# The first four up units of a fused two-block kernel multiply x before it is normalised; scale and shift are applied in PSUM

## The edit

The first four up units multiply x times the per-channel scale, without the per-token inverse root and without the shift. x reaches them tile by tile as the residual is added. When the inverse root is known, VectorE multiplies the four PSUM banks by it, and ScalarE adds a bias per output channel, which TensorE computes as w_up times the shift in thin matmuls. From the fifth unit on the units multiply the normalised h, as before. Two of the first units and two of the later ones lie in extra tiles (`w_more`), so that weights are split earlier in GpSimd's order. The first four pairs now take all eight banks, and the loop begins with the seventh pair. The squares of x are summed over channels in four column groups of one bank, in place of matmuls that spread the sum to all partitions, and the inverse is taken on a 128 x 4 tile and spread by TensorE. GpSimd makes two of the low parts of h in place of four. The diff, cut to its core:

```diff
-        ("up", 44, 2, [columns(a["w_up"], 0), columns(a["w_up"], FF)]),
+        ("out_s", 4, 1, quarters(a["w_out"], 4 * P)),
+        ("up_0", 1, 1, columns(a["w_up"], 0)), ("out_g_0", 1, 1, quarters(a["w_out"], 0)),
+        ("up_1", 1, 1, columns(a["w_up"], FF)), ("out_g_1", 3, 1, quarters(a["w_out"], 0, 1)),
+        ("up_2", 42, 2, [columns(a["w_up"], P), columns(a["w_up"], FF + P)]),
...
+    FIRST["up"] = FIRST["up_2"] - 2
+    OUT_G = [FIRST["out_g_0"]] + [FIRST["out_g_1"] + i for i in range(3)]
+    UP = [FIRST["up_0"], FIRST["up_1"]] + [FIRST["up"] + i for i in range(2, 44)]
+    def unit_place(u):
+        if u in UP[0:2] + UP[4:6]:
+            more = w_more[UP.index(u) % 2]
+            return more[:, 0, :], more[:, 1, :]
+        slot = 1 if u == OUT_G[0] else u % 2
+        return w_hi[:, slot, :], w_lo[:, slot, :]
+    def place_free(u):
+        if u in UP[0:2]:
+            return S("outputs_mm"), 2
+        if u in OUT_G:
+            return S("units_done"), FIRST["out_s"] + 3 + OUT_G.index(u)
+        return S("units_done"), FIRST["up"] + {2: -1, 3: 0, 4: 1, 5: 2, 6: 3, 7: 4}[UP.index(u)]
...
+    GROUPED = 3
+    squares_in_groups = (norm_sq[:, 0, :], norm_sq[:, 1, :], norm_acc[:, :], norm_root[:, :])
...
+    LOW_BY_POOL = [1, 3]
+    LOW_BY_DVE = [m for m in range(KT) if m not in LOW_BY_POOL]
...
+        def split_placed(u):
+            split(u, u % 4, 16 * (u // 4 + 1), unit_place(u))
         for u in range(4):
             split(u, u, 16)
-        stream(4, FIRST["up"] + 2)
+        stream(4, UP[0])
+        for u in range(UP[0], UP[4]):
+            split_placed(u)
         residual_odd()
+        split_placed(UP[4])
+        split_placed(UP[5])
         low_odd()
-        stream(FIRST["up"] + 2, UNITS)
+        split_placed(UP[6])
+        split_placed(UP[7])
+        stream(UP[8], UNITS)
...
+        def sum_group(g):
+            pe.wait_ge(S("norm_squared"), KT * GROUPED + 4 * g + 4)
+            for i in range(4):
+                mm = nc.tensor.matmul(ps[32 * i:32 * i + 32, 7, :], const("mean").broadcast_to([P, 32]), squares_in_groups[i],
+                                      start=(g == 0), stop=(g == 1), skip_group_check=True)
+            mm.then_inc(S("group_sums"), 1)
+        def sum_groups():
+            pe.wait_ge(S("group_sums"), 3)
+            for t in range(BLOCKS):
+                mm = nc.tensor.matmul(ps[:, 7, t:t + 1], norm_acc[:, t * P:(t + 1) * P], const("pick"), start=True, stop=True)
+            mm.then_inc(S("norm_ss"), 1)
...
+        def bias(n):
+            hi, lo = unit_place(UP[n])
+            wait_unit(UP[n])
+            for k in range(KT):
+                for part, w in enumerate((hi, lo)):
+                    mm = nc.tensor.matmul(ps[:, 3, 2 * n:2 * n + 2], w[:, k * P:(k + 1) * P], shift_parts[:, k, :],
+                                          start=(k == 0 and part == 0), stop=(k == KT - 1 and part == 1))
+            if n == 3:
+                mm.then_inc(S("bias_stage"), 1)
+        def up_part(n, k, bank):
+            hi, lo = unit_place(UP[n])
+            mm = triple(ps[:, bank, :], hi[:, k * P:(k + 1) * P], lo[:, k * P:(k + 1) * P], h_hi[:, k, :], h_lo[:, k, :],
+                        k == 0, k == KT - 1)
+            if k == KT - 1:
+                mm.then_inc(S("units_done"), 1)
+        pe.wait_ge(S("bias_stage"), 2)
+        bias(0)
         spread(2, T, "rinv_spread")
-        sum_tiles(3, (S("rinv_ready"), 3))
+        for n in range(1, 4):
+            bias(n)
+        for at in range(KT + 2):
+            if at < KT:
+                pe.wait_ge(*h_done(2, at))
+                up_part(0, at, 0)
+                up_part(1, at, 1)
+            if at == 4:
+                pe.wait_ge(S("rinv_ready"), 3)
+                sum_group(0)
+            elif at == KT - 1:
+                sum_group(1)
+            if at == 2:
+                pe.wait_ge(S("bias_stage"), 4)
+            if at >= 2:
+                up_part(2, at - 2, 2)
+                up_part(3, at - 2, 3)
+            if at == KT - 1:
+                sum_groups()
+            elif at == KT:
+                spread(3, T, "rinv_ready")
         def ffn(i, up, down, modulation, between):
             base, f = FT * i, FIRST[up]
             if i == 1:
                 pe.wait_ge(*x_done(2, 3))
-            for mm in two_units(f, modulation, (0, 1)):
-                mm.then_inc(S("units_done"), 1)
-            for r in (2, 3):
-                if i == 1:
+                for mm in two_units(f, modulation, (0, 1)):
+                    mm.then_inc(S("units_done"), 1)
+                for r in (2, 3):
                     if r == 2:
                         sum_squares(6, T)
                     else:
                         spread(6, T, "rinv_spread")
-                wait_unit(f + r)
-                channels(ps[:, r, :], (f + r) % 2, h_hi, h_lo).then_inc(S("units_done"), 1)
-            with pe.Fori(1, FT // 2) as turn:
+                    wait_unit(f + r)
+                    channels(ps[:, r, :], (f + r) % 2, h_hi, h_lo).then_inc(S("units_done"), 1)
+            else:
+                for n in (4, 5):
+                    wait_unit(UP[n])
+                for k in range(KT):
+                    pe.wait_ge(*h_done(3, k))
+                    up_part(4, k, 4)
+                    up_part(5, k, 5)
+                for n in (6, 7):
+                    wait_unit(UP[n])
+                    if n == 7:
+                        pe.wait_ge(S("first_scaled"), 4)
+                    channels(ps[:, n, :], UP[n] % 2, h_hi, h_lo).then_inc(S("units_done"), 1)
+                for r in range(4):
+                    wait_unit(UP[8 + r])
+                    pe.wait_ge(S("taps_done" if r % 2 == 0 else "gated"), 1 + r // 2)
+                    channels(ps[:, r, :], UP[8 + r] % 2, h_hi, h_lo).then_inc(S("units_done"), 1)
+            with pe.Fori(3 if i == 0 else 1, FT // 2) as turn:
...
+            if k == GROUPED:
+                if m >= 4:
+                    act.wait_ge(S("group_sums"), 1)
+                dst = squares_in_groups[m % 4]
...
+            if i == 3 and m == KT - 1:
+                act.wait_ge(S("units_done"), FIRST["up"] + 4)
             activate(dst[:, m, :], normed(m)[:, 0:n], ACT.Identity, bias=shift(m)).then_inc(S("h_hi_ready"), 1)
...
+        act.wait_ge(S("mod_ready"), 2)
+        activate(shift_parts[:, :, 0], mod[:, 24:32, 0], ACT.Copy).then_inc(S("bias_stage"), 1)
         act.wait_ge(S("y_ready"), 8)
-        post_squares(2, lambda m: act.wait_ge(*out_ready(m)), mo, lambda m: MIX_BANKS[m])
+        post_squares(2, lambda m: act.wait_ge(*out_ready(m)), KEPT + 1, lambda m: MIX_BANKS[m])
         copy_rinv(2, norm_rinv[:, :])
-
-        def modulate(k, i, shift, residual):
-
-            for m in range(KT):
-                square(k, m, lambda m: xT[:, m, :], lambda m: act.wait_ge(*x_done(residual, m)))
-            root(k)
-            for m in range(KT):
-                shifted(i, m, h_hi, shift)
-
-        modulate(3, 2, lambda m: mod[:, 24 + m, 0:1], 0)
-
-        def ffn_pair(i, up, j, s, n):
+        for m in range(KT):
+            act.wait_ge(*x_done(0, m))
+            activate(h_hi[:, m, :], xT[:, m, :], ACT.Copy, scale=scale_in[:, 2, m:m + 1]).then_inc(S("h_hi_ready"), 1)
+            square(GROUPED, m, lambda m: xT[:, m, :], lambda m: None)
+        act.wait_ge(S("group_sums"), 2)
+        activate(norm_acc[:, :], ps[:, 7, :], ACT.Copy).then_inc(S("group_sums"), 1)
+        root(GROUPED)
+        for m in range(KT):
+            shifted(3, m, h_hi, lambda m: mod[:, 24 + m, 0:1])
+        for r in range(4):
+            act.wait_ge(S("first_scaled"), r + 1)
+            activate(ps[:, r, :], ps[:, r, :], ACT.Identity, bias=up_bias[:, r:r + 1]).then_inc(S("first_biased"), 1)
...
+        def plain_low(i, m, gain):
+            dve.wait_ge(S("h_hi_ready"), KT * i + m + 1)
+            vec.scalar_tensor_tensor(h_lo[:, m, :], xT[:, m, :], gain(m), h_hi[:, m, :].bitcast(F32),
+                                     ALU.mult, ALU.subtract).then_inc(S("h_ready"), 1)
+        def bias_sum():
+            dve.wait_ge(S("bias_stage"), 3)
+            parts = ps[:, 3, 0:8].rearrange("p (n i) -> p n i", i=2)
+            vec.tensor_reduce(up_bias[:, :], parts, AX.X, ALU.add).then_inc(S("bias_stage"), 1)
+        def gated_residual():
+            invert(2)
+            dve.wait_ge(S("rinv_ready"), 3)
+            dve.wait_ge(*h_done(1, KT - 2))
+            dve.wait_ge(*h_done(1, KT - 1))
+            for m in range(KT):
+                if m >= 2:
+                    dve.wait_ge(*x_done(0, m - 2))
+                src = mo2[:, m, :] if m <= KEPT else ps[:, MIX_BANKS[m], :]
+                vec.scalar_tensor_tensor(norm_t[:, m % 2, :], src, gate_out[:, 0, m:m + 1], norm_rinv[:, :],
+                                         ALU.mult, ALU.mult).then_inc(S("branch_normed"), 1)
+                if m % 2 == 0:
```

(122 more changed lines are left out.)

90 lines of the change are left out of this document (28 added, 62 removed).

## What the kernel has to compute

```python
def first_block(...):
    ...
    x = x + gt1 * rmsnorm(yx @ w_out[i], g_post_mix[i])

    hx = modulate(rmsnorm(x, g_pre_ffn[i]), sh2, sc2)      # h * (1 + scale) + shift
    x = x + gt2 * rmsnorm(conv_ffn(hx, rows, GRID_W, w_up[i], w_cf[i], b_cf[i], w_down[i]), g_post_ffn[i])

def conv_ffn(h, rows, width, w_up, w_cf, b_cf, w_down):
    u, gate = jnp.split(h @ w_up, 2, axis=-1)               # 2 x 2816 columns
    u = dwconv_grid(u, w_cf, b_cf, rows, width)             # 3 x 3 taps, depthwise
    return (jax.nn.silu(u) * gate) @ w_down
```

## Baseline

| | before |
|---|---|
| time, median of 3 runs | 1464.11 us (1462.46 to 1471.2) |
| the profiled execution: its time | 1459.95 us |
| the profiled execution: its span | 1458.1 us |
| TensorE matmuls busy | 1382.9 us, 95% |
| VectorE busy | 891.7 us, 61% |
| ScalarE busy | 398.1 us, 27% |
| GpSimd busy | 837.2 us, 57% |
| mean TensorE clock granted | 0.975 of full speed |
| TensorE's share of the chain that ended last | 83% |

### Profiler output for the unedited kernel

How to read it: one execution, slowest core, us unless ns; L and a number is a source line. 1 busy time by engine, 2 the same in 40 slices (tenths; PEclk the granted TensorE clock), 3 DMA queues, 4 the chain that set the end, 5 groups by cost and what they waited for, 6 DMA issues and landing times.

```text
span 1458.1 us, 19719 instructions
## 1 busy us (share of the span) xinstructions
PE 1382.9 (95%) x6923; PEld 1115.3 (76%) x6923; DVE 891.7 (61%) x1274; ACT 398.1 (27%) x757; POOL 837.2 (57%) x651
## 2 busy tenths in 40 slices
PE   5898889989699999999999999999799999999998
PEld 4676768878378888888877888767588888888887
DVE  5676488763666666674018789745675888887000
ACT  3431223332422222211013202355423233232000
POOL 1233334425466666667775677432267777777664
PEclk9889999989899999999999999999999999999999
DMA  9356222212123333345332232211032333333332
GB/s 354 128 187 216 59 58 49 68 44 64 39 80 93 101 100 89 100 128 172 94 111 61 85 101 87 73 56 47 26 98 85 96 101 101 87 100 93 91 94 83
DMA packets 224459, 142.05 MB, mean 97 GB/s; under 512 B 5611, under 2 KB 211088, under 8 KB 224400
## 3 DMA queue, kind: packets, MB, share of 16 engines
q1 hardware_dynamic: 221333, 136.45, 31.2%
q10 hardware_dynamic: 3067, 4.78, 1.0%
HBM read 139.12 MB, written 2.10 MB: 97 GB/s over the span
## 4 chain that ended last, share of the span: by engine, by line
PE 83%; DVE 8%; issue 4%; ACT 2%; POOL 2%; DMA 0%; POOLq 0%; SPq 0%; DVEq 0%; ACTq 0%
PE ps L553 25%; PE ps L554 24%; PE ps L555 24%; PE ps L845 2%; DVE norm_acc L1698 1%; POOL w_lo L516 1%; PE ps L1088 1%; PE ps L1104 1%; PE ps L1117 1%; DVE SS L1991 1%; ACT h_hi L1198 1%; PE ps L639 1%; DVE xT L2162 1%; POOL w_hi L513 1%; DVE h_lo L1719 1%
## 5 line engine op out<-in xcount | busy, mean ns | idle before, releaser
L516 POOL TENSOR_TENSOR w_lo<-raw,w_hi 128x1024 fp32r<-128x1024 f32 x213 | 535.1, 2512 | 17.8
L553 PE MATMUL ps<-h_hi,w_hi 128*128 128x512 f32 x1064 | 427.3, 402 | 12.7 <-DVE h_lo L1719 7.1
L554 PE MATMUL ps<-h_lo,w_hi 128*128 128x512 f32 x1064 | 418.9, 394 | 0.0
L555 PE MATMUL ps<-h_hi,w_lo 128*128 128x512 f32 x1064 | 418.7, 394 | 0.0
L512 POOL TENSOR_TENSOR w_hi<-raw,cst 128x16 fp32r<-128x16 f32 x213 | 63.3, 297 | 573.6 <-PE ps L555 515.4
L553 PEld LDWEIGHTS ps<-h_hi,w_hi 128*128 128x128 f32 x1064 | 202.2, 190 | 65.9 <-issue 18.8
L555 PEld LDWEIGHTS ps<-h_hi,w_lo 128*128 128x128 f32 x1064 | 202.4, 190 | 43.5
L554 PEld LDWEIGHTS ps<-h_lo,w_hi 128*128 128x128 f32 x1064 | 202.7, 190 | 39.7
L513 POOL TENSOR_SCALAR w_hi<-raw 128x1008 fp32r<-128x1008 f32 x213 | 232.8, 1093 | 0.0
L2080 DVE SCALAR_TENSOR_TENSOR f_acc<-ps,par,f_acc 128x441 f32<-128x441 f32 (+2 forms) x176 | 122.3, 695 | 50.3 <-ACT f_acc L1198 27.9
L553 PE MATMUL ps<-f_hi,w_hi 128*128 128x512 f32 x352 | 138.4, 393 | 0.5 <-POOL w_lo L516 0.5
(11 more groups left out here) (301 smaller groups left out, 1944.3 us busy)
## 6 DMA issues: line engine op xcount, KB each, us to landing
raw<-in_w_up SPq DMA_DIRECT2D x88, 512.0 KB, 3.7
raw<-in_w_in SPq DMA_DIRECT2D x59, 512.0 KB, 3.7
raw<-in_w_down SPq DMA_DIRECT2D x32, 512.0 KB, 3.7
ada_first<-in_w_ada SPq DMA_DIRECT2D x8, 1024.0 KB, 10.2
raw<-in_w_out SPq DMA_DIRECT2D x16, 512.0 KB, 3.6
v_tok<-in_w_ada SPq DMA_DIRECT2D x14, 512.0 KB, 6.1
raw<-in_w_down SPq DMA_DIRECT2D x16, 384.0 KB, 3.3
ada<-in_w_ada SPq DMA_DIRECT2D x10, 512.0 KB, 5.4
```

What stands on the lines that cost most here:

```text
L516: pool.tensor_tensor(w_lo[:, slot % 2, :], raw[:, slot, :], w_hi[:, slot % 2, :].bitcast(F32), ALU.subtract).then_inc(S("lo_split"), 1)
L553: nc.tensor.matmul(dst, lhs_hi, rhs_hi, start=first, stop=False)
L554: nc.tensor.matmul(dst, lhs_hi, rhs_lo, start=False, stop=False)
L555: return nc.tensor.matmul(dst, lhs_lo, rhs_hi, start=False, stop=last)
```

## On the chip

New time over old: 1.0134, so slower.

| | before | after |
|---|---|---|
| time, median (lowest to highest) | 1464.44 us (1462.46 to 1471.2) | 1484.41 us (1481.43 to 1487.66) |
| ratio to before, 95% interval | 1 | 1.0134 (1.011 to 1.0158) |
| the profiled execution: time / span | 1459.95 / 1458.1 us | 1487.66 / 1485.8 us |
| TensorE matmuls busy | 1382.9 us | 1400.3 us |
| mean TensorE clock granted | 0.975 | 0.965 |

The changed kernel is 20 us slower, 1.3%. The forecast was 1472 us with a range up to 1481 us.

A forecast was written before the change was run, and what follows sets the result against it. VectorE's backlog was to bound TensorE's thirteenth unit, at 472 instead of about 464 us: 8 us lost, plus 1 to 4 us for slow clock, little given back; summed as 8 to 10 us, forecast 1472 us, range 1460 to 1481.

The forecast's parts named there:

- the mechanism of the backlog: At TensorE's thirteenth unit: it needs the fifth pair's taps, the early lead can't be worked off, TensorE idles some 15 us.
- the small bias multiplies cost about 1 us: In TensorE's queue, before the first taps: the thin multiplies of w_up by the shift take about 1 us.
- the start of the first taps at 424 us: VectorE's first convolution taps: they start some 18 us later, near 424 instead of 406.35 us.
- the saving of 3.4 us by the dropped reciprocal: Between residual and normalised h: dropping the long reciprocal of 3.36 us saves 3.4 us before the first taps.
- the collision of GpSimd and VectorE: Between the residual tiles: some 2 us of VectorE waits where GpSimd adds at the same time.
- VectorE's time for a pair: Four pairs waiting in PSUM: VectorE with ScalarE takes 9.98 us for one, 11.14 with a table load.
- the slow clock behind the wait: After TensorE idles ahead of its thirteenth unit: half a clock may be left behind, priced at 1 to 4 us.
- 8 us for the sum of squares behind the early units: In TensorE's queue: the sum of squares stands behind most of the four early units, about 8 us.

## Afterwards

### Why the prediction was wrong

**The main cause.** The changed kernel took 1484.41 us, 20 us more than before, where 8 us more were forecast. The four early units gave TensorE work in its gap, but what they produced could not be used until the inverse root was known, and that came much later than before: the first convolution taps started 60.3 us behind the end of the output projection, in the kernel before 37.3 us. The largest single part of the loss that a run isolates is the bias: 64 thin multiplies, w_up times the shift, took 11.2 us of TensorE ahead of the early units (1.79 and 9.37 us), and 12.3 to 13.0 us in three other traces of kernels that have them. With these multiplies and the waits for them left out, so that the shift was missing from the first four units, the kernel took 1475.69 us in place of 1484.41, 8.7 of the 20 us; rows place 5.1 to 7.6 us of this between the projection's end and TensorE's thirteenth unit. The second part is a collision: a weight split moved to where VectorE works on the input of the output projection. With it moved behind that work the stretch up to the projection's end took 27.5 us in place of 31.4, and the kernel 1481.1 us, 3.3 us less. Against a kernel that keeps the collision, has eight tiles for the squares and was measured in the same runs, it is 4.2 us less, but the ratio to before hardly moved (1.0133 against 1.0134), so this size is less sure. With both edits, and the statistics earlier as well, it took 1472.48 us and was still 11.0 us slower than the kernel before in the same runs (1461.45 us). In that trace 7.2 us of it can be placed: 1.9 ahead of the projection's end, where TensorE waited 1.63 us for a weight split that the moved one had made late; 2.5 from there to TensorE's thirteenth unit; and 2.8 behind that, where TensorE came out of a wait of 11.96 us at half its clock. No run splits this remainder further.

**Right: the mechanism of the backlog.** The prediction said that the early lead can't be worked off, because TensorE's thirteenth unit needs the fifth pair's taps, and that TensorE would idle some 15 us there. It waited 14.2 us in the changed kernel and also without the bias. A shift of the first taps passed on to the thirteenth unit nearly whole: counted from the projection's end, the taps came at 55.1 us without the bias in place of 60.3, and the unit at 98.3 us in place of 103.4.

**Wrong, the largest: "the small bias multiplies cost about 1 us".** They took 11.2 us of TensorE. A multiply with 128x2 output still loads a full 128 x 128 of weights: 16 took 1.79 us while the granted clock was near 1, and most of the other 48 ran at 0.50, one every 0.21 us. The 16 ahead of the spread of the inverse root for the residual cost little: that spread was over 4.5 us behind the projection's end, and 4.3 us without them. The 48 behind it held back the first unit, which started 13.9 us behind the projection and 9.1 us without them. Behind them TensorE stood idle only 0.56 us up to the spread of the inverse root of x, so the later work could not catch up.

**Wrong: the start of the first taps at 424 us.** They started at 439.96 us. Of the 16 us, 10.7 were there at the end of the projection already (379.68 against 369.03 us): 5.8 are the lengthened stretch ahead of it, for which the prediction had no term, and 4.9 lie ahead of that in this one trace and look like scatter. The other 5 us are the bias: counted from the end of the projection the prediction had the first taps 55 us behind it (424 less 369), they came at 60.3, and with the bias multiplies left out at 55.1 us. That the last two figures agree is in part luck, since the 3.4 us saved by the dropped reciprocal and the 8 us for the place of the statistics, both in that sum, did not bear out as they stood.

**Wrong: the saving of 3.4 us by the dropped reciprocal.** The new statistics put alone into the kernel before gave 1464.0 against 1462.85 us, a ratio of 1.0017 (0.9997 to 1.0038). A copy, two more steps on TensorE and their hand-overs stand where the reciprocal stood: from the last residual tile to the first scaled one it took 7.9 us, in the kernel before 6.0. The term should have been the whole chain from the last square to the first scaled tile, and not one instruction in it.

**Wrong in size: the collision of GpSimd and VectorE.** The prediction gave it 2 us in the residual stretch, and there it was about right: two operations took 1.77 us each in place of 0.75. It also sat ahead of the projection's end, for which the prediction had no term: VectorE's gate multiply took 2.66 us in place of 0.69, four low parts 5.50 in place of 2.50. The Trainium skill, in "SBUF — State Buffer", section "SBUF: two separate sides", says that VectorE and GpSimd share a pair of ports to SBUF as an exclusive lock, taken by a VectorE operation with two SBUF inputs for its whole length against a GpSimd operation that reads SBUF. By that rule the trace agrees: the multiply reads two tiles in SBUF and ended 0.55 us behind GpSimd's 2.39 us split, and with the split moved it took 0.69 us again.

**Wrong, to the good side: VectorE's time for a pair.** The prediction took 9.98 us, and 47.7 us from the first taps to the thirteenth unit. It was 43.2 us (439.96 to 483.12), mostly because the eight taps took 5.81 us in the unrolled pairs against 6.57 us in the loop, and because no table load stood ahead of the fifth pair.

**About right: the slow clock behind the wait**, priced at 1 to 4 us. From the thirteenth unit to the down projection it took 176.1 us against 173.4.

**Wrong as a cost: 8 us for the sum of squares behind the early units.** ScalarE's wait of 7.7 us for the first group sum cost nothing: with eight tiles for the squares it vanished, and the kernel took 1485.27 us. With the statistics also moved forward in TensorE's order, the inverse root of x was spread 8.5 us earlier, counted from the projection's end, but the first taps came only 1.4 us earlier, and the time (1483.99 us) can't be told from that: VectorE then waited 6.47 us for GpSimd, and GpSimd 11.11 us for the first units. So the wait in the queue was real, but taking it away did not bring the taps forward.

### What to carry to other kernels

Filling an engine's gap pays only if the result moves what the next engine is waiting for: here the consumer had hardly any slack (about 10.6 us a pair against 10.9), so its first start was what counted, and the added work stood ahead of it. Count matmuls with one or two columns and price them by measured ones (here 0.11 us each at full clock and 0.21 at half), and price a replaced step by the whole chain that takes its place. When work is moved to GpSimd's free time, look up what VectorE does at that moment: here a multiply of 0.69 us took 2.66. And see what the moved work makes late: here a split moved out of the way cost TensorE a wait of 1.65 us.

### What the hardware showed that was not expected

- The profile had TensorE busy for 5.00 of 5 us with thin multiplies from 385 to 390 us, yet the granted clock was 0.50 there (1.2 GHz); it had been 0.98 in the 5 us before, when these multiplies began behind the dense ones of the projection.
- The same eight taps took 5.81 us where the pairs are written out and 6.57 us in the loop, though one takes about 0.69 us in both; the difference lies between the instructions. That the loop's addresses from registers are the reason is argued, not shown.
- Matmuls into four 32-column groups of one bank overlapped: the eight records of a group sum took 1.04 us together in the chain of the changed kernel, at about 0.6 us each.
